# A two-layer transformer in fp32 on eight cores: weight units of 512 KB, down projections as streams of blocks, near feed-forwards in two halves

**Profile.** The page is one execution under the profiler, slowest core; times in us unless marked ns, Lnnn a source line. Parts: engine busy times, 40 slices in busy tenths (PEclk is TensorE's granted clock), DMA queues, the critical chain, the costliest instruction groups (busy, mean ns, idle before and its releaser), DMA issues.

```text
span 1061.0 us, 17725 instructions; the slowest of 8 cores (1056.1 to 1061.0 us)
## 1 busy us (share of the span) xinstructions
PE 1009.9 (95%) x7336; PEld 936.5 (88%) x7336; DVE 596.8 (56%) x867; ACT 413.5 (39%) x711; POOL 164.4 (15%) x159
## 2 busy tenths in 40 slices
PE   5999999999999999999899999999999999988985
PEld 5999999999999999998676899999999999954631
DVE  5544443243544645556666689897679897642000
ACT  5423231132323213222445566665466665412200
POOL 0000000000000322000001144443244443200000
PEclk9999999999999999999999999999999999998999
DMA  9522331223243123111302397797567787789997
GB/s 269 147 88 92 120 119 61 65 95 98 82 129 110 61 80 99 63 54 40 96 1 60 116 309 221 218 282 233 170 183 223 226 276 245 238 240 310 309 314 224
DMA packets 61183, 168.88 MB, mean 159 GB/s; under 512 B 5168, under 2 KB 25648, under 8 KB 60976
## 3 DMA queue, kind: packets, MB, share of 16 engines
q1 hardware_dynamic: 61104, 167.76, 51.3%
HBM read 167.47 MB, written 0.26 MB: 158 GB/s over the span
## 4 chain that ended last, share of the span: by engine, by line
PE 84%; issue 9%; DVE 4%; DMA 2%; ACT 1%; POOL 0%; SPq 0%; POOLq 0%; DVEq 0%; ACTq 0%
PE tile L601 42%; PE tile L609 22%; PE tile L611 10%; PE aux L814 2%; PE tile L873 1%; DMA h<-x_t 1%; DVE w_lo L1315 1%; PE tile L782 1%; PE aux L619 1%; PE aux L802 1%; DMA raw<-w_gu 1%; PE aux L629 1%; DVE neg_max L1554 0%; PE aux L727 0%; PE tile L784 0%
## 5 line engine op out<-in xcount | busy, mean ns | idle before, releaser
L1048 ACT ACTIVATE w_hi<-raw 128x1024 fp32r<-128x1024 f32 (+2 forms) x155 | 164.6, 1063 | 355.2 <-PE tile L601 324.2
L601 PE MATMUL tile<-xg,w_hi 128*128 128x264 f32 x1760 | 289.4, 287 | 11.3 <-DVE xg L1325 10.4
L601 PEld LDWEIGHTS tile<-xg,w_hi 128*128 128x128 f32 x1760 | 245.5, 190 | 12.0 <-issue 11.1
L1315 DVE TENSOR_TENSOR w_lo<-raw,w_hi 128x1024 fp32r<-128x1024 f32 (+2 forms) x155 | 197.9, 1277 | 50.7 <-ACT w_hi L1048 47.6
L609 PE MATMUL tile<-xg_near,w_hi 128*128 128x416 f32 x720 | 217.0, 367 | 2.0 <-DVE xg_near L1325 1.9
L611 PE MATMUL tile<-xg_near,w_lo 128*128 128x208 f32 x720 | 186.1, 258 | 0.0
L601 PE MATMUL tile<-xg,w_lo 128*128 128x264 f32 x880 | 177.8, 284 | 0.0
L609 PEld LDWEIGHTS tile<-xg_near,w_hi 128*128 128x128 f32 x720 | 134.9, 187 | 3.3 <-DVE xg_near L1325 2.5
L611 PEld LDWEIGHTS tile<-xg_near,w_lo 128*128 128x128 f32 x720 | 137.2, 191 | 0.0
L601 PEld LDWEIGHTS tile<-xg,w_lo 128*128 128x128 f32 x880 | 136.6, 189 | 0.0
L601 PE MATMUL tile<-act_all,w_hi 128*128 128x264 f32 x704 | 113.8, 283 | 0.0
(11 more groups left out here) (282 smaller groups left out, 1130.6 us busy)
## 6 DMA issues: line engine op xcount, KB each, us to landing
raw<-w_gu SPq DMA_DIRECT2D x88, 512.0 KB, 4.3
raw_more<-w_gu SPq DMA_DIRECT2D x53, 512.0 KB, 4.7
raw<-w_dn SPq DMA_DIRECT2D x31, 704.0 KB, 5.0
raw_more<-w_dn SPq DMA_DIRECT2D x17, 704.0 KB, 6.0
w_tails<-w_gu SPq DMA_DIRECT2D x20, 512.0 KB, 14.4
raw<-w_ab SPq DMA_DIRECT2D x17, 512.0 KB, 4.0
raw<-w_abo SPq DMA_DIRECT2D x8, 512.0 KB, 4.1
raw_late<-w_gu SPq DMA_DIRECT2D x8, 512.0 KB, 8.5
```

Source lines behind the costliest of these rows:

```text
L601: mm = pe.matmul(pair[:, bank, 0:HALF_T], wt, x[:, part, bank * HALF_T:(bank + 1) * HALF_T], start=start and n == 0, stop=stop and n == 2)
L1048: act.activation(hi, raw, ACT.Copy).then_inc(hi_ready, 1)
L1315: dve.tensor_tensor(lo, raw, hi, ALU.subtract).then_inc(lo_ready, 1)
```

**Old kernel.**

| | before |
|---|---|
| median of 3 runs | 1062.13 us (1061.84 to 1063.71) |
| the profiled execution's own time | 1062.93 us |
| its span, slowest core (fastest core) | 1061.0 us (1056.1 us) |
| PE busy | 1009.9 us, 95% |
| DVE busy | 596.8 us, 56% |
| ACT busy | 413.5 us, 39% |
| bytes moved by DMA | 168.88 MB, mean 159 GB/s |

**Computes.**

```python
D_MODEL, SEQ, DEPTH, N_META, D_FF = 1024, 512, 2, 16, 2816     # float32 throughout

def swiglu(x, w_gate, w_up, w_down):
    return (jax.nn.silu(x @ w_gate) * (x @ w_up)) @ w_down

for l in range(DEPTH):
    h = h + 0.5 * swiglu(rms_norm(h, ffn1_norm[l]), ffn1_w_gate[l], ffn1_w_up[l], ffn1_w_down[l])
    hn = rms_norm(h, mix_norm[l])
    h = h + (ab_mixer(hn, ...) if l % 2 == 0 else swa_mixer(hn, ...))   # diff + MLA attention; window attention
    h = h + 0.5 * swiglu(rms_norm(h, ffn2_norm[l]), ffn2_w_gate[l], ffn2_w_up[l], ffn2_w_down[l])
h = rms_norm(h, final_norm)
return h[:, BLOCK:]                                             # the 512 tokens
```

**Modification.** All units have 512 KB now. A down projection is packed as a stream of 128x128 blocks in the order in which TensorE takes them, 8 blocks to a unit, so that a unit can hold blocks of two output tiles. The near feed-forwards run as the first one did, gate/up of 11 feature tiles and their down projection, twice, with one more addition into h. That halves act_near, and in the space gained lie more slots: 9 slots `raw`, 12 `raw_more` and 3 early places in place of 4, 5 and 4. Fewer places follow late (8 and 2 in place of 16 and 2). The `used` counter is counted per stretch of the stream.

```diff
-UNIT = FH * P
+UNIT = D
+BLOCKS = UNIT // P
 W_SLOTS = 4
-RAW_A = 4
-RAW_MORE = 5
-
-RAW_EARLY, RAW_TAIL, RAW_XG, RAW_W, RAW_SWA = 4, 4, 4, 8, 2
-RAW_LATE = RAW_EARLY + RAW_TAIL + RAW_XG + RAW_W + RAW_SWA
+RAW_A = 9
+RAW_XG_REGION, RAW_ACT_REGION = 5, 7
+RAW_MORE = RAW_XG_REGION + RAW_ACT_REGION
+
+RAW_EARLY, RAW_W, RAW_SWA = 3, 8, 2
+RAW_LATE = RAW_EARLY + RAW_W + RAW_SWA
...
+def down_order(near):
+
+    if not near:
+        return [(d, k) for d in range(KD) for k in range(FH)]
+    first = [(d, k) for d in range(2) for k in range(FH - 1)] + [(d, FH - 1) for d in range(2)]
+    return first + [(d, k) for d in range(2, KD) for k in range(FH)]
...
     for n in (1, 2):
-        gate_up(n, 0, NF, True, n + 1, True)
-        down(n, [0, 1], True, True, n + 2)
+        for half in range(2):
+            gate_up(n, half * FH, (half + 1) * FH, True, n + 1, half == 0)
+            down(n, half, True, half == 1, n + 2)
...
+    near_ring = [(first_near_unit + i) % RAW_A for i in range(RAW_A)] + [RAW_A + i for i in range(RAW_MORE)]
...
-    later = [ring + RAW_EARLY + i for i in range(RAW_TAIL + RAW_XG + RAW_W)]
-    first_round = early + [(at_ring + i) % ring for i in range(ring)] + later
+    later = [ring + RAW_EARLY + i for i in range(RAW_W)]
+    first_round = early + [near_ring[(at_ring + i) % ring] for i in range(ring)] + later
...
-        act_near = place("act_near", [P, NF, 2, NEAR], F32R, c)
-        raw_more.append(place("raw_more3", [P, UNIT], F32, c))
-        raw_end = place("raw_end", [P, 1, D], F32, c)
+        act_near = place("act_near", [P, FH, 2, NEAR], F32R, c)
+        end_act_near = c[0]
+        more = [place(f"raw_more{RAW_XG_REGION + i}", [P, UNIT], F32, c) for i in range(RAW_ACT_REGION)]
+        raw_more += more
...
             def down(st):
-                for n, t in enumerate(st.tiles):
...
+                seen = -1
+                for i, (d, k) in enumerate(st.order):
+                    t, u = st.tiles[d], st.u0 + i // BLOCKS
+                    if k == 0:
+                        tile_free(t)
+                    if i % BLOCKS == 0:
+                        pe.wait_ge(lo_ready, u + 1)
+                    if k > seen:
+                        seen = k
+
+                        pe.wait_ge(act_lo_ready, st.act - FH + k + 1)
+                    x = act_near if st.near else act_all
+                    mm = (near_tokens if st.near else all_tokens)(
+                        banks(t), u, i % BLOCKS, x[:, k, :, :], k == 0, k == FH - 1)
+                    if i in st.marks:
+                        mm.then_inc(used, 1)
```

More of the change, by code:

```diff
@@ L109, in plan, with add @@
 def plan(w):
-    stages, units = [], []
-    at = dict(o=0, a=0, r=0, f=0, low=0, part=0)
-    def add(kind, tiles, **more):
+    stages, units, used_at = [], [], []
+    at = dict(o=0, a=0, r=0, f=0, low=0, part=0, used=0)
+    def add(kind, tiles, order=None, packed=None, **more):
         st = Stage(kind, tiles, **more)
@@ L126, in add @@
                 units.append(dict(src=src, width=width))
-            t.last_unit = t.units[-1]
+                used_at.append(None)
+            t.last_unit = t.units[-1] if t.units else None
+        st.order = order
+        if order:
+            st.u0 = len(units)
+            for n in range(len(order) // BLOCKS):
+                units.append(dict(src=packed[n, :, :], width=UNIT))
+                used_at.append(None)
+        st.marks = {}
+        if order:
+            for i, (d, k) in enumerate(order):
+                if i % BLOCKS == BLOCKS - 1 or k == FH - 1:
+                    at["used"] += 1
+                    st.marks[i] = at["used"]
+                if i % BLOCKS == BLOCKS - 1:
+                    used_at[st.u0 + i // BLOCKS] = at["used"]
+                if k == FH - 1:
+                    tiles[d].done_at = at["used"]
+                    tiles[d].last_unit = st.u0 + (i + 1) // BLOCKS - 1
+        else:
+            for t in tiles:
+                for u in t.units:
+                    at["used"] += 1
+                    used_at[u] = t.done_at = at["used"]
         if st.near and kind in ("gu", "dn"):
@@ L153, in gate_up, with down @@
         return st
[L155 to L159, removed]
+    def down(n, half, near, last, norm):
+        tiles = [Tile("down", "h", d, [], k=FH, near=near) for d in range(KD)]
+        i0 = (n * 2 + half) * FH
+        return add("dn", tiles, order=down_order(near), packed=w["dn"][i0:i0 + FH, :, :], near=near, last=last,
+                   norm=norm, act=at["f"], scale=0.5)
     for half in range(2):
         gate_up(0, half * FH, (half + 1) * FH, False, 0, half == 0)
-        down(0, [half], False, half == 1, 1)
+        down(0, half, False, half == 1, 1)
     ab = lambda n: [(w["ab"][n, :, :], KD * P)]
@@ L264, in plan @@
     ring = RAW_A + RAW_MORE
+    near_ring = [(first_near_unit + i) % RAW_A for i in range(RAW_A)] + [RAW_A + i for i in range(RAW_MORE)]
     at_ring = (first_whole_unit - first_near_unit) % ring
     early, swa_slots = [ring + i for i in range(RAW_EARLY)], [ring + RAW_LATE - RAW_SWA + i for i in range(RAW_SWA)]
-    later = [ring + RAW_EARLY + i for i in range(RAW_TAIL + RAW_XG + RAW_W)]
-    first_round = early + [(at_ring + i) % ring for i in range(ring)] + later
+    later = [ring + RAW_EARLY + i for i in range(RAW_W)]
+    first_round = early + [near_ring[(at_ring + i) % ring] for i in range(ring)] + later
     next_round = first_round[:KD] + swa_slots + first_round[KD:]
     for u, un in enumerate(units):
+        un["used_at"] = used_at[u]
         un["whole"] = u >= first_whole_unit
@@ L274, in plan @@
         elif u < first_whole_unit:
-            un["slot"] = (u - first_near_unit) % ring
+            un["slot"] = near_ring[(u - first_near_unit) % ring]
         elif u - first_whole_unit < len(first_round):
@@ L324, in build @@
         c = [at_xg]
-        raw_more = [place(f"raw_more{i}", [P, UNIT], F32, c) for i in range(3)]
+        raw_more = [place(f"raw_more{i}", [P, UNIT], F32, c) for i in range(RAW_XG_REGION)]
         at_xg_near = c[0]
         xg_near = place("xg_near", [P, KD, 2, NEAR], F32R, c)
+        assert c[0] <= end_xg
+        c = [at_xg_near]
+        at_pt_swa = c[0]
+        pt_swa = place("pt_swa", [P, 2, SWA_ITEMS * P], F32, c)
+        o_own = place("o_own", [P, KD, OWN], F32, c)
+        own_raw = [place(f"own_raw{i}", [P, 2 * P], F32, c) for i in range(2)]
         assert c[0] <= end_xg
@@ L347, in build @@
         c = [at_act]
-        act_near = place("act_near", [P, NF, 2, NEAR], F32R, c)
-        raw_more.append(place("raw_more3", [P, UNIT], F32, c))
-        raw_end = place("raw_end", [P, 1, D], F32, c)
-        assert c[0] <= end_act
+        act_near = place("act_near", [P, FH, 2, NEAR], F32R, c)
+        end_act_near = c[0]
+        more = [place(f"raw_more{RAW_XG_REGION + i}", [P, UNIT], F32, c) for i in range(RAW_ACT_REGION)]
+        raw_more += more
+        cursor[0] = max(end_act, c[0])
         c = [at_act]
@@ L354, in build @@
         c = [at_act]
-        e_swa = place("e_swa", [P, SWA_ITEMS, NEAR], F32, c)
-        at_pt_swa = c[0]
-        pt_swa = place("pt_swa", [P, 2, SWA_ITEMS * P], F32, c)
         q_pre = place("q_pre", [P, KD, OWN], F32, c)
@@ L362, in build @@
         sv = place("sv", [P, 2, P], F32, c)
-        o_own = place("o_own", [P, KD, OWN], F32, c)
         row_raw = place("row_raw", [P, HALF_D], F32, c)
@@ L366, in build @@
         rows_in_tok = place("rows_in_tok", [P, 2, HALF_D], F32, c)
-        own_raw = [place(f"own_raw{i}", [P, 2 * P], F32, c) for i in range(2)]
-        assert c[0] <= at_act + NF * 2 * NEAR * 4
+        assert c[0] <= end_act_near
         raw_slots = [place(f"raw{i}", [P, UNIT], F32) for i in range(RAW_A)]
-        raw_more.append(place("raw_more4", [P, UNIT], F32))
-        at_raw = cursor[0] - (RAW_A + 1) * UNIT * 4
         raw_slots += raw_more
@@ L381, in build @@
         late_slots = [h[:, :, NEAR + i * P:NEAR + (i + 1) * P] for i in range(2)]
[L382 to L385, removed]
+        late_slots.append(tab[:, :, NEAR:NEAR + D // 4])
         c = [at_w]
[L387 to L392, removed]
+        late_slots += [place(f"raw_late{i}", [P, 1, D], F32, c)[:, :, :] for i in range(RAW_W)]
         c = [at_pt_swa]
@@ L423, in build @@
                                           for n in ("gl", "ga", "gn", "sn", "ul", "ua", "pa", "pn"))
+        c = [at_rows]
+        e_swa = place("e_swa", [P, SWA_ITEMS, NEAR], F32, c)
         c = [at_rows]
@@ L520, in whole_columns, with used_by @@
             return raw[:, c0 // width:c0 // width + 1, c0 % width:c0 % width + n]
+        def used_by(u):
+            return units[u]["used_at"]
         block = ctx.enter_context(nc.Block())
@@ L527, in load @@
                 un = units[u]
+                if un["slot"] == RAW_A + RAW_MORE + RAW_EARLY and un["before"] is None:
+                    sp.wait_ge(used, swa.tiles[0].done_at - 1)
```

(57 more changed lines are left out.)

**Estimate beforehand.** TensorE was taken to bound the near feed-forwards and DMA's bytes the tail; 1062 - 19 (eleven units loaded earlier) + 2 (VectorE stalls) = 1045 us, range 1037 to 1057 us.

**After the run.** The edit saved 1.4% of the run time.

| | before | after |
|---|---|---|
| median | 1062.59 us (1061.84 to 1063.71) | 1047.42 us (1047.26 to 1047.96) |
| ratio | | 0.9858, 95% interval 0.9845 to 0.9870 |
| span of the profiled run, slowest core | 1061.0 us | 1045.6 us |
| mean of the 8 cores' spans | 1058.5 us | 1043.7 us |
| near stages end, mean of the 8 cores | 933.0 us | 933.9 us |

The change takes 15.2 us off. Up to the end of the near stages (told by the first column sum of the window attention on TensorE) nothing is gained, 0.9 us is lost. The whole gain lies behind that point, in what is called the tail here: the mean span falls by 14.8 us, so the tail falls by 15.7 us.

A forecast was written before the change was run, and what follows sets the result against it.

The forecast's parts named there:

- one large term: Tail: eleven units, 5.77 MB, are loaded before the near stages end; at 300 GB/s that is 19 us less.
- a small one: Near stages: 1 to 2 us allowed for stalls at the two extra changes of stage; 2 us in the sum.
- TensorE doesn't take this back: Tail: gate/up needs the same 43 us, the down projection still waits for DMA a few of its 37 us.
- the tail's rate as a constant: Tail: DMA moves about 300 GB/s from 934 us on, and the saved bytes are counted at that rate.
- The places needed late: Late places for whole units, 34 in all against 31: they don't hold the loads up.
- VectorE and the halves: Near stages: added additions cost VectorE 12 us in 314, busy 0.85 instead of 0.81, mostly hidden.
- The strongest way to the other side: Near layers: VectorE falls behind at each half, TensorE starves 10 to 12 us per layer: 1066 us; chance of slower 0.07.

**Why the prediction came out near the time, and where it was off.**

The forecast was 1045 us; the kernel takes 1047.4 us. It was added up from one large term, 19 us less for eleven units loaded earlier, and a small one, 2 us more for VectorE. The large term names the main cause and is too high.

**The cause.** The main cause of the gain is that the deeper ring of slots brings 24 instead of 13 of the last stages' weight units into the core before the near stages end, at a time when TensorE sets the pace and DMA has a quarter of its time free. That takes bytes out of a tail that was bound by the bytes. With the loads of the changed kernel held at 13 units, and nothing else undone, the time rose from 1047.2 to 1058.5 us: 11.3 of the 15.9 us gained on that chip. The gain lies in the last down projection, which shrank from 35.5 to 19.7 us in the mean of the 8 cores. The forecast named this cause.

**The size of that term: "TensorE doesn't take this back".** The forecast put the term at 19 us, 5.77 MB at 300 GB/s, all of it gained, and had the last down projection still waiting for DMA by a few us. This is the step that was wrong; the term measured 11.3 us. Three things are seen in its place. The tail moved 5.0 MB less in the mean of the 8 cores (31.2 instead of 36.2 MB), not 5.77. DMA stood still for about 3 us near 965 us. And above all TensorE took over: the last down projection now runs at TensorE's own 0.87 us per unit, 19.6 us from its first to its last matmul on seven of eight cores, with no wait for DMA on them. With 3.7 MB fewer bytes to load at the very end the kernel took 1047.3 us, the same. From 35.5 us down to 19.6 us there are 15.9 us to gain in that stage, whatever DMA does, so 19 us were never to be had. The row that told this was there: TensorE was busy for 23.4 of 37 us of that stage before the change. Each of those busy times also held the latency of a unit that ran by itself (1.08 us, against 0.87 us in a run), so even 23.4 us overstated what TensorE needs.

**A second cause that was not named.** The forecast took the tail's rate as a constant, and it changed with the kernel. Before, some of the places for late units were columns of 512 B or 1 KB left over beside other buffers; the change removed four of these places. In 984 to 1029 us, with DMA busy all the time, its rate went from 307 to 326 GB/s in the mean of the 8 cores. In the kernel held at 13 units, four of the eight places over the buffers of the split weights were then cut into pieces of 512 B again (and the other four into 2 KB). The rate fell from 324 to 311 GB/s and the time rose by another 5.2 us to 1063.65 us, where the kernel before has 1063.11 us. The sizes of the packets were in the profile of the kernel before (25648 of 61183 under 2 KB, 16757 of them in the tail), and the forecast did not read them. The Trainium skill, in "DMA: Bandwidth & Descriptors", section "Why small descriptors are slow (HBM only)", tells of a fixed overhead per packet; by that rule small packets go slower, and the trace agrees, with 311 against 324 GB/s. The section "Specifications" of that page of the Trainium skill names 512 B as the size from which a transfer reaches the full rate; with pieces of just that size among the places the rate was 4% lower here, and the measurement decides.

How much of the gain would be left with 24 units and the small pieces together was not run. An estimate: 31.2 MB at 311 instead of 324 GB/s take 4 us longer. On the slowest core of the changed kernel the last two units were waited for 0.17 us each, so there DMA ends just in time, and such a delay would show in the time.

**The places needed late.** The forecast said that the places for whole units, 34 in the changed kernel and 31 before, don't hold the loads up. They do: near 965 us DMA has nothing to do for about 3 us. Two of the places lie over a buffer of the window attention, and SyncE waits until TensorE has read it; the other 32 hold units that are not yet multiplied. SyncE's waits (SPq) in 955 to 975 us, and the rates in forty slices of that stretch, changed kernel, core 0:

```profile
SPq L579 <- PE tile L1003: 10.1, 1, 10.1
```

```profile
GB/s 291 336 326 266 311 303 295 320 336 344 295 311 311 295 401 369 393 385 107 33 25 0 0 0 66 131 270 442 385 287 303 123 320 197 385 361 262 188 303 328
```

In the changed kernel this does little harm, since TensorE's pace sets the end: 3.7 MB less to load gained nothing.

**VectorE and the halves.** The forecast allowed 1 to 2 us for 12 us more work on VectorE. The near stages end 0.9 us later in the mean. In the kernel before with the halves alone the time did not move (ratio 0.9996, 0.9985 to 1.0006). So this term was right, at the low end of what it allowed. The strongest way to the other side, VectorE starving TensorE for 10 us per near layer, didn't come: VectorE's work in the 314 us of the near stages rose from 255 to 266 us, and TensorE's idle time there to 0.3 us.

That the forecast came so near is in part luck. It counted 19 us for the units, where 11.3 us were measured, and left out the faster loads, which were worth 5.2 us on top of that; the two errors have opposite signs. The cap that TensorE sets, 15.9 us, was not in the sum at all. With the other stages as they are, 1062.6 less 15.9 us is 1046.7 us, so the forecast of 1045 us lies below what that cap allows.

**What to carry to other kernels.**

Where a stage is bound by bytes and the one ahead of it by TensorE, count the units that are already on chip when the second stage begins: the slots that are full at that point are worth their bytes at the tail's rate, up to the point where TensorE's own pace sets the tail, and not a byte further. Work out that pace from matmuls that run back to back, not from a stage in which each of them starts alone after a wait. And look at how the destination of a load lies in SBUF: leftover space in 512 B columns holds a unit as well as a whole place does, but with such places among them the loads ran 4% slower here, and where DMA was the bound, that cost 5.2 us. When a wait is added for an experiment, check which loads stand behind it in the same queue.

**What the runs showed of the hardware.**

- With all eight cores loading at once, and DMA busy for 0.98 to 1.01 of 984 to 1029 us, the 16 DMA engines of a core moved 299 to 311 GB/s in the kernel before and 319 to 331 GB/s in the changed one, where four places fewer lie in pieces of 512 B or 1 KB. In the kernel held at 13 units they moved 314 to 330 GB/s with the late places over the split weights whole, and 307 to 314 GB/s with four of them in pieces of 512 B and four in pieces of 2 KB.
- The kernel whose end DMA sets differed more between the sets of runs than the one whose end TensorE sets: the kernel before took 1062.6, 1066.5 and 1063.1 us; the changed kernel took 1047.4 us in the first set and 1047.2 us in the third, and with fewer bytes at the end 1047.3 us in the second.
- A group of four fp32 matmuls of 128x512 took 1.08 us when it started alone and 0.87 us per group in a run of sixteen, both at a granted clock of 1.00.
- SyncE issued all loads in one order: with a wait added ahead of eleven weight units, the load of the own rows (0.5 MB) behind them came so late that VectorE waited 11.1 us for it.
